# Expert rows weighted at the PSUM eviction and added by scatter onto the x1 rows in DRAM

## What was changed

The pair weights, divided by alpha, are spread over the slots by sixteen more one-hot matmuls (into PSUM bank 5) ahead of the loop. VectorE multiplies each result by gate row and slot weight in one operation as it leaves PSUM. The scatters add onto the rows of x1 in DRAM; the light one must have landed before the heavy one is issued, and an empty slot adds to one of 128 spare rows behind the 1024. The last stage loads these sums and normalises them (epsilon divided by alpha squared): VectorE takes the statistics and the gain, ScalarE multiplies by the inverse deviation, GpSimd adds the bias row; the last tile is finished on VectorE. TensorE has no part in it.

```diff
-        self.x1d = d("x1_rows", (T, D))
-        self.ybuf = d("expert_rows", (2 * T, D))
+        self.x1d = d("x1_rows", (T + P, D))
...
-        yq = self.ybuf.rearrange("r (q d) -> (r q) d", q=4)
+        sumq = self.x1d.rearrange("r (q d) -> (r q) d", q=4)
...
-            at_row = [ys[:].rearrange("p (t q) -> p t q", t=TT), xT[:]]
+            at_row = [ys[:].rearrange("p (t q) -> p t q", t=TT), wd[:, 0, 0, :].rearrange("p (t q) -> p t q", t=TT)]
+            at_w = [wd[:, 0, 1 + k, 0:TT * NCOL].rearrange("p (t c) -> p t c", t=TT) for k in range(2)]
...
                 sp.dma_start(self.b2[:], self.i["ln2_b"].partition_broadcast(P)).then_inc(self.s_again, 16)
+                sp.wait_ge(s_x0, 2)
+                sp.dma_start(self.x1d[T:, :], xg[:]).then_inc(s_spare, 16)
...
-                sp.wait_ge(s_G, n + 1)
+                sp.wait_ge(s_lyfree, n + 1)
+                sp.wait_ge(s_yfree, n + 1)
                 for t in range(TT):
-                    sp.dma_start(x1[:, t], self.x1d[t * P:(t + 1) * P, :]).then_inc(s_x1[t], 16)
-                sp.wait_ge(s_yfree, n + 1)
-                sp.wait_ge(s_lyfree, n + 1)
-                for t in range(TT):
-                    sp.dma_start(yt(t), yb[t]).then_inc(s_y[t], 16)
-                for t in range(TT):
+                    sp.dma_start(rows[:, t], self.x1d[t * P:(t + 1) * P, :]).then_inc(s_sum[t], 16)
+                for t in range(TT - 1):
                     sp.wait_ge(s_o, t + 1)
                     sp.dma_start(self.out[t * P:(t + 1) * P, :], z[:, t]).then_inc(s_st, 16)
+                sp.wait_ge(s_last, 1)
+                sp.dma_start(self.out[(TT - 1) * P:, :], z[:, TT - 1]).then_inc(s_st, 16)
...
                 def scatter(b):
                     pool.wait_ge(s_lyd, b + 2)
-                    g.indirect_dma_start(out=yq, out_offset=bass.IndirectOffsetOnAxis(ap=asgq[:, b:b + 1], axis=0),
-                                         in_=yl[:], in_offset=None, bounds_check=quarter_end, oob_is_err=False).then_inc(s_lout, 16)
-                    pool.wait_ge(s_yd, b + 2)
-                    g.indirect_dma_start(out=self.ybuf, out_offset=bass.IndirectOffsetOnAxis(ap=smap[:, b:b + 1], axis=0),
-                                         in_=ys[:], in_offset=None, bounds_check=asg_end, oob_is_err=False).then_inc(s_out, 16)
+                    g.indirect_dma_start(out=sumq, out_offset=bass.IndirectOffsetOnAxis(ap=asgq[:, b:b + 1], axis=0),
+                                         in_=yl[:], in_offset=None, compute_op=ALU.add).then_inc(s_lout, 16)
                     pool.wait_ge(s_lout, 16 * (b + 1))
                     pool.sem_inc(s_lyfree, 1)
+                    pool.wait_ge(s_yd, b + 2)
+                    g.indirect_dma_start(out=self.x1d, out_offset=bass.IndirectOffsetOnAxis(ap=srow[:, b:b + 1], axis=0),
+                                         in_=ys[:], in_offset=None, compute_op=ALU.add).then_inc(s_out, 16)
                     pool.wait_ge(s_out, 16 * (b + 1))
                     pool.sem_inc(s_yfree, 1)
...
-                pool.wait_ge(s_lasg, 9)
+                pool.wait_ge(s_lasg, 5)
...
+                pool.wait_ge(s_dst, 6)
...
+                for t in range(TT - 1):
+                    pool.wait_ge(s_scaled, t + 1)
+                    g.tensor_tensor(z[:, t], z[:, t], self.b2[:], ALU.add).then_inc(s_o, 1)
...
+                for k in range(2):
+                    pe.wait_ge(s_hotw, k + 1)
+                    for t in range(TT):
+                        m = m_.matmul(ps[:, 5, 0:NCOL], at_row[k][:, t, :], at_w[k][:, t, :], start=k + t == 0, stop=k == 1 and t == TT - 1)
+                m.then_inc(s_Y, 1)
...
-                def residual(t):
-                    if t > 3:
-                        pe.wait_ge(s_read, t - 3)
-                    pe.wait_ge(s_x1[t], 16)
-                    for half in range(2):
-                        m_.matmul(sums(t, half), al[:], x1[:, t, half * 512:half * 512 + 512], start=True, stop=False)
...
-                        for half in range(2):
-                            m = m_.matmul(sums(t, half), dg[:, t % 2, k, :], yt(t)[:, k, half * 512:half * 512 + 512], start=False, stop=k == 1)
-                    m.then_inc(s_sum, 1)
...
-                diagonals(0)
                 for t in range(TT):
-                    if t + 1 < TT:
-                        diagonals(t + 1)
                     act.wait_ge(s_var, t + 1)
-                    a.activation(ve[:, t % 2, 1:2], ve[:, t % 2, 0:1], ACT.Sqrt).then_inc(s_std, 1)
+                    a.activation(ve[:, t, 1:2], ve[:, t, 0:1], ACT.Sqrt).then_inc(s_std, 1)
+                    if t < TT - 1:
+                        act.wait_ge(s_gain, t + 1)
+                        a.mul(z[:, t], z[:, t], ve[:, t, 1:2]).then_inc(s_scaled, 1)
...
-                lk(v.tensor_tensor(self.wts[:, 0], sel[:], gw[:], ALU.mult))
+                lk(v.scalar_tensor_tensor(out=self.wts[:, 0], in0=sel[:], scalar=1.0 / ALPHA, in1=gw[:], op0=ALU.mult, op1=ALU.mult))
                 lk(v.tensor_tensor(self.wts[:, 1], eg[:], self.wts[:, 0], ALU.mult))
...
-                for q in range(4):
-                    v.tensor_scalar(asgq[q * LC:(q + 1) * LC, :], asgl[:], 4.0, float(q), ALU.mult, ALU.add).then_inc(s_lasg, 1)
...
+                for k in range(2):
+                    lk(v.tensor_tensor(at_w[k], self.c(C_IOTA, NCOL).unsqueeze(1).to_broadcast([P, TT, NCOL]), b3(colf[:, k], NCOL), ALU.is_equal))
+                    v.tensor_tensor(at_w[k], at_w[k], b3(self.wts[:, k], NCOL), ALU.mult).then_inc(s_hotw, 1)
+                lk(v.tensor_scalar_add(spare[:], self.c(C_PCOL, 1), float(T)))
+                v.tensor_scalar(srow[:], tok[:], spare[:, 0:1], None, ALU.min).then_inc(s_dst, 1)
+                v.tensor_scalar(srowl[:], tokl[:], spare[0:LC, 0:1], None, ALU.min).then_inc(s_dst, 1)
+                dve.wait_ge(s_dst, 2)
+                for q in range(4):
+                    v.tensor_scalar(asgq[q * LC:(q + 1) * LC, :], srowl[:], 4.0, float(q), ALU.mult, ALU.add).then_inc(s_dst, 1)
+                dve.wait_ge(s_Y, 1)
+                lk(v.tensor_copy(wsl[:], ps[:, 5, 0:NCOL]))
+                dve.sem_inc(s_yd, 1)
+                wsll4 = wsll[:].rearrange("p (c q) -> p c q", q=4)
+                for q in range(4):
+                    v.tensor_copy(wsll4[:, :, q], wsl[q * LC:(q + 1) * LC, NB:]).then_inc(s_wq, 1)
+                dve.wait_ge(s_wq, 4)
+                for q in range(4):
+                    v.tensor_copy(wslq[q * LC:(q + 1) * LC, :], wsll[:]).then_inc(s_wq, 1)
+                dve.wait_ge(s_wq, 8)
                 for q in range(4):
                     v.tensor_copy(gate2q[q * LC:(q + 1) * LC, :], self.gate2[q * LC:(q + 1) * LC, q * Q:(q + 1) * Q]).then_inc(s_gq, 1)
                 dve.wait_ge(s_gq, 4)
...
-                    v.tensor_tensor(yl[:], ps[:, 4, 256:256 + Q], gate2q[:], ALU.mult).then_inc(s_lyd, 1)
+                    v.scalar_tensor_tensor(out=yl[:], in0=ps[:, 4, 256:256 + Q], scalar=wslq[:, bass.ds(b, 1)], in1=gate2q[:], op0=ALU.mult, op1=ALU.mult).then_inc(s_lyd, 1)
                     dve.wait_ge(s_Y, b + 2)
                     dve.wait_ge(s_yfree, b + 1)
-                    v.tensor_tensor(ys[:].rearrange("p (a d) -> p a d", a=2), ps[:, 5:7, :], self.gate2[:].rearrange("p (a d) -> p a d", a=2), ALU.mult).then_inc(s_yd, 1)
+                    v.scalar_tensor_tensor(out=ys[:].rearrange("p (a d) -> p a d", a=2), in0=ps[:, 5:7, :], scalar=wsl[:, bass.ds(b, 1)],
+                                           in1=self.gate2[:].rearrange("p (a d) -> p a d", a=2), op0=ALU.mult, op1=ALU.mult).then_inc(s_yd, 1)
 
                 cb = Chain(dve, s_cv)
                 dve.wait_ge(self.s_again, 32)
                 for t in range(TT):
-                    j, bank = t % 2, SUM_BANKS[t % 4]
-                    rows = ps[:, bank:bank + 2, :].rearrange("p a b -> p (a b)")
-                    dve.wait_ge(s_sum, t + 1)
-                    cb.link(v.bn_stats(st[:, 0, :], sums(t, 0)))
-                    cb.link(v.bn_stats(st[:, 1, :], sums(t, 1)))
+                    dve.wait_ge(s_sum[t], 16)
+                    cb.link(v.bn_stats(st[:, 0, :], rows[:, t, 0:512]))
+                    cb.link(v.bn_stats(st[:, 1, :], rows[:, t, 512:D]))
                     cb.link(v.bn_aggr(mv[:], st[:].rearrange("p a b -> p (a b)")))
-                    v.tensor_scalar_add(ve[:, j, 0:1], mv[:, 1:2], LN_EPS).then_inc(s_var, 1)
-                    v.scalar_tensor_tensor(out=z[:, t], in0=rows, scalar=mv[:, 0:1], in1=self.g2[:], op0=ALU.subtract, op1=ALU.mult).then_inc(s_read, 1)
-                    dve.wait_ge(s_read, t + 1)
+                    v.tensor_scalar_add(ve[:, t, 0:1], mv[:, 1:2], LN_EPS / ALPHA ** 2).then_inc(s_var, 1)
+                    cb.link(v.scalar_tensor_tensor(out=z[:, t], in0=rows[:, t], scalar=mv[:, 0:1], in1=self.g2[:], op0=ALU.subtract, op1=ALU.mult))
                     dve.wait_ge(s_std, t + 1)
```

(34 more changed lines are left out.)

## What the kernel has to compute

```python
x = _post_ln(alpha * x + (1 + g1) * mixer, ln1_g, ln1_b)        # x1
u = _layernorm(x) * (1 + sc2) + sh2
# router: best of 4 groups, then the best 2 of its 8 experts
w_pair = softmax(top_v) * g_w            # two weights per token
h = silu(u @ w_gate[e]) * (u @ w_up[e]) @ w_down[e]   # for both e of a token
y = sum over the 2 experts of w_pair * h
out = _post_ln(alpha * x + (1 + g2) * y, ln2_g, ln2_b)
```

## The kernel as it stood

| | before |
|---|---|
| measured time, median of 3 | 1540.34 us |
| span of the profiled execution | 1539.4 us |
| TensorE (PE) busy | 1457.2 us, 95% |
| gate products in the loop, line 1875, 320 of them | 142.4 us busy |
| VectorE (DVE) busy | 566.3 us, 37% |
| ScalarE (ACT) busy | 357.4 us, 23% |
| GpSimd (POOL) busy | 97.5 us, 6% |
| HBM read / written | 289.86 / 25.76 MB |
| software DMA queue (gathers and scatters) | 8064 packets, 16.80 MB |

### One profiled run, no edit

One profiled execution on the slowest core, in us unless ns is written; L12 is line 12 of the kernel. 1 busy time (PEld: TensorE's weight loads), 2 busy tenths in 40 slices (PEclk: granted clock), 3 DMA queues, 4 the chain that ended last, 5 costly groups with the idle time before them and its releaser, 6 DMA issues. The chain is left out here.

```text
span 1539.4 us, 19792 instructions
## 1 busy us (share of the span) xinstructions
PE 1457.2 (95%) x7307; PEld 810.2 (53%) x7308; DVE 566.3 (37%) x1134; ACT 357.4 (23%) x738; POOL 97.5 (6%) x97
## 2 busy tenths in 40 slices
PE   7999999989989899998999389999999999999987
PEld 4455554448868567664555354444444444444443
DVE  2222126567779334344877721011011011111118
ACT  1122122137634344442111111111111111111111
POOL 0000002000000000000000011111111111111110
PEclk9999999999999999999999579999999999999999
DMA  9401011128730200004111489969789879999965
GB/s 343 156 28 41 0 8 29 43 60 253 251 112 1 110 0 0 0 0 148 69 69 55 161 347 394 389 219 419 315 328 423 315 322 404 424 391 394 425 281 209
DMA packets 101798, 305.49 MB, mean 198 GB/s; under 512 B 18354, under 2 KB 61662, under 8 KB 92537
## 3 DMA queue, kind: packets, MB, share of 16 engines
q1 hardware_dynamic: 93064, 287.08, 48.5%
q0 software_dynamic: 8064, 16.80, 3.0%
q10 hardware_dynamic: 624, 1.03, 0.2%
HBM read 289.86 MB, written 25.76 MB: 205 GB/s over the span
## 5 line engine op out<-in xcount | busy, mean ns | idle before, releaser
L1891 PE MATMUL ps<-w_down_sb,hidT 128*128 x320 | 153.4, 612 | 0.0
L1875 PE MATMUL ps<-w_gate_sb,x_slotsT 128*128 x320 | 142.4, 598 | 0.4 <-ACT x_slotsT L1974 0.4
L453 PE MATMUL ps<-w_in_tok,uT 128*128 128x512 f32 (+2 forms) x384 | 141.5, 529 | 0.0
L1875 PE MATMUL ps<-w_up_sb,x_slotsT 128*128 x320 | 140.6, 592 | 0.0
L1551 PE MATMUL ps<-uT,hT 128*128 128x512 f32 x256 | 114.5, 601 | 0.0
L620 PE MATMUL ps<-uT,mod 128*128 128x512 f32 x256 | 112.7, 601 | 0.8 <-PEq L209 0.8
L2128 DVE TENSOR_TENSOR hid<-silu_g,ps 128x512 f32<-128x512 f32 x20 | 13.8, 688 | 259.0 <-PE ps L1875 259.0
L453 PEld LDWEIGHTS ps<-w_in_tok,uT 128*128 128x128 f32 x384 | 72.6, 190 | 65.5 <-issue 43.9
L1875 PEld LDWEIGHTS ps<-w_gate_sb,x_slotsT 128*128 128x128 f32 x320 | 61.4, 192 | 77.6 <-issue 77.6
L1875 PEld LDWEIGHTS ps<-w_up_sb,x_slotsT 128*128 128x128 f32 x320 | 60.8, 190 | 76.5 <-issue 76.5
L1891 PEld LDWEIGHTS ps<-w_down_sb,hidT 128*128 128x128 f32 x320 | 55.8, 189 | 65.1 <-issue 64.3
(11 more groups left out here) (403 smaller groups left out, 1875.1 us busy)
## 6 DMA issues: line engine op xcount, KB each, us to landing
light_gate_sb<-in_w_gate SPq DMA_DIRECT2D x20, 2048.0 KB
light_up_sb<-in_w_up SPq DMA_DIRECT2D x20, 2048.0 KB
light_down_sb<-in_w_down SPq DMA_DIRECT2D x20, 2048.0 KB
w_gate_sb<-in_w_gate SPq DMA_DIRECT2D x12, 2048.0 KB, 13.3
w_up_sb<-in_w_up SPq DMA_DIRECT2D x12, 2048.0 KB, 17.6
w_down_sb<-in_w_down SPq DMA_DIRECT2D x12, 2048.0 KB
mod<-in_w_ada SPq DMA_DIRECT2D x8, 1024.0 KB, 8.3
w_ada_late<-in_w_ada SPq DMA_DIRECT2D x8, 1024.0 KB, 6.8
```

The costliest lines, as they stand in the source:

```text
L453: mm = nc.tensor.matmul(ps[:, 2 + g, 0:n], self.uT[:, k, t * P:(t + 1) * P], wt[:, k, c0:c0 + n], start=k == 0, stop=k == KD - 1)
L1875: m = m_.matmul(ps[:, bank, :], xT[:, k, :], wt[:, bass.ds(buf, 1), k, :].rearrange("p a f -> p (a f)"), start=k == 0, stop=k == KD - 1)
L1891: m = m_.matmul(ps[:, 5 + half, :], hT[:, k, :], wd[:, bass.ds(buf, 1), k, half * 512:half * 512 + 512].rearrange("p a f -> p (a f)"), sta ...
```

## Expected

Each stretch was given its own limit: TensorE's path in the head, DMA engines in the loop's heavy-turn runs, VectorE in the tail. The sum was 1540 +6 +5 -10, so 1541 us, range 1530 to 1554.

## Timing with the edit

Slower: a run takes 1.1% more time than it did.

| | before | after |
|---|---|---|
| measured time, median | 1540.96 us (4 runs) | 1556.26 us (4 runs, 1555.77 to 1558.16) |
| ratio | | 1.0106, 95% interval 1.0092 to 1.0119 |
| span of the profiled execution | 1539.4 us | 1553.9 us |
| software DMA queue | 8064 packets, 16.80 MB, 3.0% of 16 engines | 9984 packets, 21.51 MB, 6.3% |
| TensorE waits for light_up_sb | 1.1 us | 9.5 us |

The kernel lost 15.3 us by the medians. The two traces, cut at the same instructions, place it. The cuts are the second group of map matmuls (line 1850 before, 1852 after), VectorE's first `hid` product, its last eviction to `y_slots`, the first statistics of the last stage, and the end.

A forecast was written before the change was run, and what follows sets the result against it.

The forecast's parts named there:

- Head: Ahead of the loop: sixteen more small matmuls put 7.3 us on TensorE's path, some returned by the clock; about +6 us.
- give-back: Head: if the sixteen matmuls bring the clock's rise forward, some time returns; the first sixteen products ran 1.7 us over mean.
- Loop: Expert loop: extra DMA traffic of adding and padded rows is not absorbed in heavy-turn runs; 0 to +10 us, likeliest +5.
- term a turn: Loop: padded rows and destination reads add an estimated 0.9 MB a turn, 2.1 us at 422 GB/s.
- Start of the last stage: Before the first tile: serial scatters cost the light one's landing, but no weighted sum precedes; VectorE still starts near 1497.
- Tiles of the last stage: Last stage: VectorE 3.3 us a tile, 26 for eight, 2 allowed for slowing with GpSimd; tail -10 us.

## Afterwards

### Why the prediction was wrong

**The outcome and its main cause.** The change cost 15.3 us (1540.96 to 1556.26), where 1541 us, 1530 to 1554, was forecast. The main cause is that the scatters add. Adding keeps the DMA engines busy for longer per row, in turns that had no DMA time to spare, and it delays the last stage. With the scatters writing instead of adding, which leaves the sum over experts out, and all else as changed, the kernel took 1543.21 us, 13.1 us less. The second cause is that GpSimd's additions slow one VectorE operation in the last stage, which cancelled the gain expected there. With the gain row, one of that operation's two inputs, read from PSUM instead of SBUF and nothing else altered, it took 1546.51 us, 9.8 us less. With both causes removed (and padded rows dropped, the sum again left out) it took 1531.84 us, against 1540.59 us for the kernel before. By the traces the tiles of the last stage came out 11 us above their forecast and the loop 5; the head and the start of the last stage are within 1 us of theirs.

**Head: +6 us forecast, +6.5 measured; the size was right.** The step was that sixteen small matmuls, 7.3 us, stand on TensorE's path and the clock gives a little back. They took 3.67 and 3.62 us, and the stretch grew from 28.8 to 35.4 us, by 6.5. The give-back does not show against the kernel before: the first sixteen products took 9.01 us against 8.86. It shows against the changed kernel with the sixteen matmuls left out and one weight for every slot: there the products took 10.16 us and the stretch 30.2 us, so 5.2 us are the matmuls' by that trace. Without them it is still 1.4 us longer than before, 1.3 of it in these products.

**Loop: +5 us forecast, +10.0 measured; right mechanism, mis-sized.** The step was that adding reads the destination, an estimated 0.9 MB and 2.1 us of DMA time a turn with the padded rows, and that only runs of heavy turns fail to absorb it. The place was right: the whole loss came behind three heavy turns in a row, where the light_up load of 1361.14 us took 32.73 us to land and TensorE stood for 8.6 us. The term a turn was a little low: the software queue's share rose from 3.0% of 1539.4 us to 6.3% of 1553.9 us, 51.7 us of all 16 engines over twenty turns, 2.6 us each. What failed was turning that into a most likely 5 us, though the 10.0 lie at the edge of the 0 to 10 that was allowed. The kernel before already waited 1.1 us at that point, after a load of 25.24 us, and the waits grew by 8.4 us. Three turns' extra time, 3 x 2.6 = 7.8 us by this mean over all turns, is near that, which fits a run that leaves no slack at its end. It is an estimate and not shown: against plain writes of the same rows adding took 41 us of all 16 engines, 2.05 us a turn and 6.2 for three, while the waits grew by 9.2 (0.3 to 9.5). Behind the long wait the granted clock was 0.50 from 1392 to 1396 us, and the turn lost another 1.6 us: the turn took 39.34 us (hid at 1384.55 and 1423.89), 29.12 of it the length of a turn without a wait and 8.62 the wait. The padded rows, counted in the same term, were the small part: dropping them alone gave 1554.74 us, 1.5 us less, and the software queue's share went only from 6.3% to 5.0%, while plain writes with the padded rows have 3.7%.

The Trainium skill, "DMA: Bandwidth & Descriptors", section "Rules for kernel authors", says that an accumulating DMA reads its destination and writes it later, and that one must wait for the earlier DMA's semaphore before touching the same bytes. The traces agree with a second pass over the rows: the last heavy scatter landed in 6.18 us adding and in 3.33 us writing. They don't show the reads themselves, as the counted HBM reads are the same 281.47 MB in both.

**Start of the last stage: no change forecast; right by luck.** The step was that two serial scatters cost only what the removed weighted sum gives back. From the last eviction to the first statistics it was 13.0 against 13.4 us. But with plain writes in the same order it was 8.9 us: order and removed sum together gave 4.5 us back, and adding, which this step didn't price, took 4.

**Tiles of the last stage: -10 us forecast, +1.2 measured; this step failed outright, and it is the largest part of the error.** The step took VectorE's other operations at their old durations, 3.3 us a tile, and allowed 2 us in all for GpSimd and VectorE slowing each other. The subtraction and multiplication by the gain row went from 1.27 to 3.01 us, and a tile took 4.88 us; over the eight VectorE took 38.8 us, against 39.2 before. Before, that operation read the sums from PSUM; after, both tensors lie in SBUF. The operation ran from 1520.40 to 1523.41 us and GpSimd's add until 1522.33: only 1.08 us of it came after the add ended, of the 1.28 it needs alone, so it hardly moved for the 1.93 us beside the add. In seven of eight tiles that is 7 x 1.74 = 12 us. The old row was a duration for operands in PSUM and SBUF with GpSimd idle, and it was used for two operands in SBUF with GpSimd at work. In the first tile, before GpSimd started, the operation took 1.28 us, and with the gain row in PSUM it took 1.27 us in every tile, in seven of them with the add running. There VectorE's part of the stage took 26.7 us.

The Trainium skill, "GPSIMD Engine Reference", section "Key points", says that GpSimd shares its SBUF interfaces with VectorE and contends with VectorE instructions that have two SBUF inputs. The trace agrees: with two SBUF inputs the operation took 3.01 us beside the add. With the gain row in PSUM, the operation and the statistics, which read one SBUF input each, took 1.27 and 0.68 us beside it.

### What to carry to other kernels

Before a scatter is made to add, price it in the stretch where the DMA engines are fullest, and look at the waits there: a DMA wait that already exists, be it 1 us, is a sign that the run of turns before it has little slack. Here 7.8 us more DMA time by estimate went with 8.4 us more waiting, and the clock lost behind the long wait cost 1.6 us on top. When an elementwise operation moves to GpSimd, check which VectorE operations will run beside it with two operands in SBUF, and put one of the operands into PSUM if a bank is free; here that gave 9.8 us. A row with a duration carries over only if the operands lie in the same memories and the same engines are at work beside it.

### What was not expected of the hardware

- Beside GpSimd's two-operand f32 add (2.34 us), a VectorE operation on 128x1024 with two SBUF operands took 3.01 to 3.12 us instead of 1.28. The add itself took 2.34 to 2.35 us, beside that operation and beside the one with its gain row in PSUM, so by these rows only VectorE paid.
- An adding scatter costs more packets, not more counted bytes: 9984 against 8064 packets at the same 21.51 MB, and the page's HBM count is 281.47 MB read in both, so it does not show the reads of the destination. What grew is the queue's share of time (6.3% against 3.7%). GpSimd's issue also took longer, 1.61 against 1.03 us for the light scatter.
- Dropping padded rows of an adding scatter left the packets at 9984 while the bytes fell to 16.81 MB.
